# The front of a hybrid MLA and pooling block: the adaLN shift moved from the activations to the projection's outputs

### What is the reference?

```python
c_act = jax.nn.silu(c)
mod = (c_act @ w_ada + b_ada)[:, None, :]               # 1024 -> 6 x 1024
sh1, sc1, gt1, sh2, sc2, gt2 = jnp.split(mod, 6, axis=-1)

h = rmsnorm(x, g_mix) * (1.0 + sc1) + sh1
proj = h @ w_in                                         # 1024 -> 256 + 128 + 64 + 512
cq, ckv, kr, u = proj[..., :256], proj[..., 256:384], proj[..., 384:448], proj[..., 448:]
y_mla = mla_mixer(cq, ckv, kr, positions, ...)          # rmsnorm of cq and ckv, rope, 4 heads, softmax
y_pool = pool_mixer(u, w_pool, pool_scale)              # means of the last 2, 4, 8, 16 tokens, minus u, @ w_pool
x = x + gt1 * (jnp.concatenate([y_mla, y_pool], -1) @ w_o)

h = rmsnorm(x, g_ffn) * (1.0 + sc2) + sh2
x = x + gt2 * ((jax.nn.silu(h @ w_gate) * (h @ w_up)) @ w_down)
out = rmsnorm(x, g_final)
```

### Which lines change?

The shift no longer goes into the activations. `HT` holds the normalised `x` times `G1` alone, taken straight from the transposes in PSUM: ScalarE writes HI, VectorE writes LO, for 512 tokens of one block of 128 features at a time; `HTf` and GpSimd's split of it are gone from the front. The shift becomes a row `sh1 @ w_in[:, :448]` (`shift_row`), is spread over the partitions (`shift_all`), and VectorE adds it to the projection's outputs `TMO`; the pooling branch gets no shift, as a constant over the tokens falls out of the mean minus `u`. The first token of the pooling windows is scaled by its count as before.

The scale columns go to TensorE as rows and come first, in two halves. Four tiles of `x` are loaded ahead of them and the other four behind `w_in`; the projection of the first four tiles is done in two halves of the features. The rotation angles, which were computed before the first root, stand behind the second group of roots; the shift's column sums stand among the splits on VectorE. The squares for the latent norms are taken after the shift has been added. Its core:

```diff
-    DVE_CHUNKS = (2, 3, 4, 5, 10, 11)
+    DVE_CHUNKS = (0, 1, 4, 5, 10, 11)
 # SP queue
-        load_sh1(0)
-        load_ada(0)
+        load_x(0)
+        load_x(1)
         (rows, positions, frequencies)
-        load_sh1(1) ... load_ada(3), load_x(1..3), four pieces of WTMraw
+        load_x(2)
+        load_x(3)
+        load_sc1(0)
+        load_sc1(1)
+        load_wtm(0)
+        load_wtm(1)
+        load_sc1(2)
+        load_sc1(3)
+        load_wtm(2)
+        load_wtm(3)
         for t in range(4, NT):
             load_x(t)
...
-        sp.wait_ge(S["sh1_rows"], 1)
+        sp.wait_ge(S["sc1_rows"], 1)
         load_wu(0)
         load_wu(1)
+        for j in range(4):
+            load_ada(j)
+        sp.wait_ge(S["t1"], 2 * KT)
+        sp.dma_start(WPraw[:], ...)
         load_ada(4)
         load_ada(5)
 # ScalarE
+        def scaled_hi(q):
+            hf, k = divmod(q, KT)
+            act.wait_ge(S["t1"], q + 1)
+            act.wait_ge(S["modcols"], 1 if k < 4 else 2)
+            act.activation(HT[:, HI, k, half(hf)], PS[:, k % 4, :], ACT.Copy, scale=G1[:, k:k + 1]).then_inc(S["h_hi"], 1)
 # VectorE
+        def scaled_lo(q):
+            hf, k = divmod(q, KT)
+            dve.wait_ge(S["h_hi"], q + 1)
+            dve.scalar_tensor_tensor(HT[:, LO, k, half(hf)], PS[:, k % 4, :], G1[:, k:k + 1],
+                                     HT[:, HI, k, half(hf)].bitcast(F32), ALU.mult, ALU.subtract).then_inc(S["h_ready"], 1)
+        roots1(0, 4)
...
+        scale_columns(0)
+        (scaled_lo 0 to 3 with wtm_lo 0 and 1 between)
+        scale_columns(1)
+        (scaled_lo 4 to 7 with wtm_lo 2 and 3 between)
+        roots1(4, 4)
         (rotation angles)
-        for j in range(1, 4):
-            accumulate(j)
+        accumulate(0)
+        accumulate(1)
+        for q in range(KT, KT + 4):
+            scaled_lo(q)
+        accumulate(2)
+        for q in range(KT + 4, 2 * KT):
+            scaled_lo(q)
         wu_lo(0)
+        accumulate(3)
         wu_lo(1)
         accumulate(4)
+        dve.wait_ge(S["colsum"], 2)
+        (shift columns split into SHP)
         accumulate(5)
         (COS and SIN)
         dve.wait_ge(S["tm_out"], NT)
+        dve.wait_ge(S["bias_all"], B["bias_all"] + 1)
+        for i in range(4):
+            dve.tensor_tensor(TMO[:, 2 * i:2 * i + 2, 0:TM], TMO[:, 2 * i:2 * i + 2, 0:TM], shift, ALU.add).then_inc(S["tm_bias"], 1)
+        accumulate(6)
+        wu_lo(2)
+        (one root for both latent norms, then the two products)
 # TensorE
+        keep_clock(24)                       # transposes of the identity
+        scale_rows(0, 0)
+        scale_rows(0, 1)
+        turn_x1(0, 0, range(4))
+        scale_turn(0)
+        scale_rows(1, 0)
+        project(0, 0, 4)
+        scale_rows(1, 1)
+        project(1, 0, 4)
+        scale_turn(1)
+        project(2, 0, 4)
+        turn_x1(0, 4, range(4))
+        project(3, 0, 4)
+        project(0, 4, KT)
+        project(1, 4, KT)
+        turn_x1(1, 0, range(4, NT))
+        project(2, 4, KT)
+        project(3, 4, KT)
+        turn_x1(1, 4, range(4, NT))
+        for t in range(4, NT):
+            project(t, 0, KT)
+            if t == 6:
+                col_sum(0)
+        col_sum(1)
+        def shift_row():
+            pe.wait_ge(S["sh1_ready"], B["sh1_ready"] + 1)
+            for a in (HI, LO):
+                for k in range(KT):
+                    ins = pe.matmul(PS[0:2, 3, 0:TM], SHP[:, 2 * k:2 * k + 2], WTM[:, a, k, :],
+                                    start=(a == HI and k == 0), stop=(a == LO and k == KT - 1))
+            ins.then_inc(S["bias_row"], 1)
+        def shift_all():
+            pe.wait_ge(S["bias_out"], B["bias_out"] + 1)
+            pe.matmul(PS[:, 2, 0:TM], ONES[0:2, :], BROW[0:2, 0:TM], start=True, stop=True).then_inc(S["bias_all"], 1)
-        pool_group(0)
+        pool_group(0, (0,))
+        shift_row()
+        pool_group(0, (1,))
+        shift_all()
         pool_group(1)
+        pool_group(2, (0,))
         (transposes of the latents)
-        pool_group(2)
+        pool_group(2, (1,))
```

More of the change, by code:

```diff
@@ L98, in hybrid_block @@
     HTf = at("HTf", 64, [P, KT, SEQ])
-    ADA0 = at("ADA0", 32, [P, 4, 4, HALF])
     QRAW = at("QRAW", 32, [P, NT, HEADS, ROPE])
@@ L135, in hybrid_block @@
     SQUART = at("SQUART", 179, [P, NT, RH])
-    SHROW = at("SHROW", 180, [P, 2, HALF])
+    SCROW = at("SCROW", 180, [P, 2, HALF])
+    BROW = at("BROW", 182, [P, HALF])
     QH0 = at("QH0", 124, [P, HEADS, 2, HALF], F32R)
@@ L199, in hybrid_block @@
     G1 = small("G1", KT)
+    SHP = small("SHP", 2 * KT, F32R)
     G2 = small("G2", KT)
@@ L228, in hybrid_block @@
         pool_const act_silu ang_ready sin_ready trig_ready dve_step pool_step
-        ss1 rs1 xn1 t1 gt_zero acc_done sh1_rows sh1_out sh1_sum colsum modcols gt_ready rowsT
+        ss1 rs1 xn1 t1 gt_zero acc_done sc1_rows sc1_out sc1_sum colsum modcols gt_ready rowsT
         hmod h_hi h_ready wtm_hi wtm_ready tm_done tm_out tm_norm kr_ready ckv_hi ckv_ready
@@ L240, in hybrid_block @@
     sc1_in = [sem(f"sc1_in{i}") for i in range(4)]
-    sh1_in = [sem(f"sh1_in{i}") for i in range(4)]
+    ring_more = [sem(f"ring_more{i}") for i in range(4)]
     ada_in = [sem(f"ada_in{i}") for i in range(2)]
@@ L258, in hybrid_block @@
     counted_on("d_add", "tm_norm", NT)
-    counted_on("xd_part", "h_ready", NT)
-    counted_on("xd_rest", "h_hi", NT)
-    counted_on("ss3", "hmod", NT)
+    counted_on("xd_part", "h_ready", 2 * KT)
+    counted_on("xd_rest", "h_hi", 2 * KT)
+    counted_on("ss3", "hmod", 1)
+    counted_on("bias_row", "sc1_rows", 2)
+    counted_on("bias_out", "sc1_out", 2)
+    counted_on("bias_all", "sc1_sum", 2)
+    counted_on("sh1_ready", "rowsT", 1)
+    counted_on("tm_sq", "ss1", NT)
+    counted_on("tm_bias", "ang_ready", 1)
+    S["cols"] = S["hmod"]
     counted_on("rs3", "kr_ready", 1)
@@ L264, in hybrid_block @@
     counted_on("fin", "xn1", NT)
-    counted_on("fin_act", "t1", NT)
+    counted_on("fin_act", "t1", 2 * KT)
     counted_on("w12first_in", "wtm0", 16)
@@ L274, in hybrid_block @@
     N_MOD = 4 * KT
-    ring_in = [(x_in[e], 32) if e < NT else ((sc1_in + sh1_in)[e - NT], 16) for e in range(16)]
+    ring_in = [(x_in[e], 32) if e < NT else (ring_more[e - NT], 0) if e < NT + 4 else (sc1_in[e - NT - 4], 16) for e in range(16)]
     x_d = x.rearrange("b (t p) d -> (b t) p d", p=P)
@@ L288, in hybrid_block @@
     wuq_d = w_uq.rearrange("l (k p) h d -> p (l k) h d", p=P)
-    DVE_CHUNKS = (2, 3, 4, 5, 10, 11)
+    DVE_CHUNKS = (0, 1, 4, 5, 10, 11)
     N_PIECES = 2 * len(DVE_CHUNKS)
     def ada_piece(j):
-        if j < 4:
-            return ADA0[:, j], sc1_in[j], 16
         ring = ADA1 if j < 8 else ADA3
-        return ring[:, j % 2], ada_in[j % 2], 16 * ((j - 4) // 2 + 1)
+        return ring[:, j % 2], ada_in[j % 2], 16 * (j // 2 + 1)
     def ada_source(ch, kh):
@@ L406, in load_ada @@
             buf, s, _ = ada_piece(j)
-            if j == 4:
-                sp.wait_ge(S["sh1_rows"], 1)
-            if j >= 4:
+            if j == 0:
+                sp.wait_ge(S["sc1_rows"], 2)
+            if j >= 2:
                 sp.wait_ge(S["acc_done"], j - 1)
@@ L413, in _, with load_sc1, load_wtm @@
         sp.dma_start(CT[:], c.rearrange("b (p t) -> p (b t)", t=KT)).then_inc(S["c_in"], 16)
-        def load_sh1(j):
-            sp.dma_start(ADAS[:, j], ada_source(j // 2, j % 2)).then_inc(sh1_in[j], 16)
+        def load_sc1(j):
+            sp.dma_start(ADAS[:, j], ada_source(2 + j // 2, j % 2)).then_inc(sc1_in[j], 16)
+        def load_wtm(i):
+            sp.dma_start(WTMraw[:, 2 * i:2 * i + 2, :], win_d[:, 2 * i:2 * i + 2, 0:TM]).then_inc(wtm_in[i], 16)
         def load_x(t):
             sp.dma_start(X[:, t, :], x_d[t]).then_inc(x_in[t], 16)
-        load_sh1(0)
-        load_ada(0)
+        load_x(0)
+        load_x(1)
         for src, r, n in ((b_ada, 0, 48), (g_mix, ROW_MIX, 8), (g_ffn, ROW_FFN, 8), (pool_scale, ROW_POOL, 4)):
@@ L447, in load_wu @@
             sp.dma_start(WUraw[:, i % 2, LO], win_d[:, :, TM + g * P:TM + (g + 1) * P]).then_inc(wu_in[i % 2], 16)
-        sp.wait_ge(S["sh1_rows"], 1)
+        sp.wait_ge(S["sc1_rows"], 1)
         load_wu(0)
         load_wu(1)
+        for j in range(4):
+            load_ada(j)
+        sp.wait_ge(S["t1"], 2 * KT)
+        sp.dma_start(WPraw[:], w_pool.rearrange("l g c d -> c (l g) d")).then_inc(S["wp_in"], 16)
         load_ada(4)
         load_ada(5)
-        sp.wait_ge(S["t1"], NT)
-        sp.dma_start(WPraw[:], w_pool.rearrange("l g c d -> c (l g) d")).then_inc(S["wp_in"], 16)
+        sp.wait_ge(S["bias_row"], B["bias_row"] + 1)
+        sp.dma_start(WUVraw[:], w_uv.rearrange("l c h v -> c (l h) v")).then_inc(S["wuv_in"], 16)
         load_ada(6)
         load_ada(7)
-        sp.wait_ge(S["tm_done"], NT)
-        sp.dma_start(WUVraw[:], w_uv.rearrange("l c h v -> c (l h) v")).then_inc(S["wuv_in"], 16)
         sp.wait_ge(S["u_done"], 2)
```

(201 more changed lines are left out.)

### What did one profiled run look like?

The page is one execution under the profiler, slowest core; times in us unless marked ns, Lnnn a source line. Parts: engine busy times, 40 slices in busy tenths (PEclk is TensorE's granted clock), DMA queues, the critical chain, the costliest instruction groups (busy, mean ns, idle before and its releaser), DMA issues.

```text
span 1040.6 us, 12647 instructions
## 1 busy us (share of the span) xinstructions
PE 993.3 (95%) x4605; PEld 817.2 (79%) x4605; DVE 678.8 (65%) x957; ACT 447.8 (43%) x759; POOL 410.2 (39%) x306
## 2 busy tenths in 40 slices
PE   5799989999999999989999999999999999999995
PEld 0598777788888887868888888888888888888884
DVE  5848865667524689857646745745846955747867
ACT  0663246867611466632432333333334542634442
POOL 1313666499603131054544643643642300037510
PEclk9699999999899999989999999999999999999998
DMA  9903110544113242356356356255356998665523
GB/s 331 355 1 103 40 41 1 182 131 130 46 58 107 100 132 91 102 182 183 131 156 207 113 168 207 102 181 183 108 175 242 340 347 324 251 204 174 200 70 153
DMA packets 119929, 165.20 MB, mean 159 GB/s; under 512 B 8694, under 2 KB 61754, under 8 KB 119868
## 3 DMA queue, kind: packets, MB, share of 16 engines
q1 hardware_dynamic: 119868, 164.40, 47.1%
HBM read 124.26 MB, written 40.11 MB: 158 GB/s over the span
## 4 chain that ended last, share of the span: by engine, by line
PE 78%; DVE 12%; ACT 3%; issue 2%; POOL 2%; DMA 2%; SPq 2%; DVEq 0%; POOLq 0%; ACTq 0%
PE PS L2138 39%; PE PS L2172 16%; PE PS L1842 13%; PE PS L1901 4%; PE PS L2016 3%; DMA ADA<-in_w_ada 1%; PE PS L2028 1%; DVE GT L1301 1%; DVE RS L1277 1%; POOL ropeQ L731 1%; ACT PR L986 1%; DVE RT L1273 1%; PE PS L2088 1%; POOL WIN L714 1%; DVE XD L1816 1%
## 5 line engine op out<-in xcount | busy, mean ns | idle before, releaser
L2172 PE MATMUL PS<-RE 128*128 128x512 f32 x924 | 210.2, 389 | 0.0
L2172 PEld LDWEIGHTS PS<-RE 128*128 128x128 f32 x924 | 173.5, 188 | 36.4 <-issue 0.5
L1313 DVE TENSOR_TENSOR RE<-REraw,RE 128x1024 fp32r<-128x1024 f32 x77 | 107.9, 1438 | 71.8 <-ACT RE L1149 70.6
L2138 PE MATMUL PS<-HT,WS 128*128 128x512 f32 x528 | 125.8, 395 | 4.6 <-ACT U L1132 4.6
L1149 ACT ACTIVATE RE<-REraw 128x1024 fp32r<-128x1024 f32 x77 | 81.4, 1061 | 101.8 <-DMA REraw<-t_scratch 66.0
L2138 PE MATMUL PS<-HB,WS 128*128 128x512 f32 x528 | 123.2, 389 | 0.0
L2138 PEld LDWEIGHTS PS<-HT,WS 128*128 128x128 f32 x528 | 100.9, 191 | 26.1 <-issue 5.0
L2138 PEld LDWEIGHTS PS<-HB,WS 128*128 128x128 f32 x528 | 99.1, 188 | 20.6
L2138 PE MATMUL PS<-HT,W 128*128 128x512 f32 x480 | 111.7, 392 | 0.0
L2138 PEld LDWEIGHTS PS<-HT,W 128*128 128x128 f32 x480 | 90.7, 189 | 18.8
L1692 DVE TENSOR_TENSOR SG<-PS,PV 128x512 f32<-128x512 f32 x22 | 15.1, 684 | 106.7 <-PE PS L2138 106.7
(11 more groups left out here) (261 smaller groups left out, 1875.6 us busy)
## 6 DMA issues: line engine op xcount, KB each, us to landing
REraw<-h_scratch SPq DMA_DIRECT2D x77, 256.0 KB, 5.0
h_scratch<-SG SPq DMA_DIRECT2D x55, 256.0 KB, 2.4
ADA<-in_w_ada SPq DMA_DIRECT2D x12, 1024.0 KB, 8.1
TW<-in_w_down SPq DMA_DIRECT2D x22, 512.0 KB, 4.3
t_scratch<-TW SPq DMA_DIRECT2D x44, 256.0 KB, 5.0
REraw<-t_scratch SPq DMA_DIRECT2D x44, 256.0 KB, 5.2
REraw<-in_w_down SPq DMA_DIRECT2D x33, 256.0 KB, 6.2
X<-in_x SPq DMA_DIRECT2D x16, 512.0 KB, 9.1
```

Source lines behind the costliest of these rows:

```text
L1313: dve.tensor_tensor(out_, full, hi.bitcast(F32), ALU.subtract).then_inc(ready, 1)
L2138: ins = pe.matmul(PS[:, bank, :], l, r, start=fresh and z == 0, stop=z == len(terms) - 1, skip_group_check=not fresh)
L2172: ins = pe.matmul(PS[:, D_BASE[p] + j, :], RE[e][:, a, 0, tok(j)], RE[e][:, b, 1, :], start=p in (1, 2, 7) and i == 0 and x_ == 0, stop=i ...
```

### How fast was the old version?

| | before |
|---|---|
| time, median of three runs | 1040.86 us |
| the profiled execution's own time | 1042.44 us |
| its span | 1040.6 us |
| TensorE busy (matmuls) | 993.3 us, 95% of the span |
| VectorE busy | 678.8 us, 65% |
| ScalarE busy | 447.8 us, 43% |
| GpSimd busy | 410.2 us, 39% |
| mean granted TensorE clock | 0.979 |
| busy TensorE, first three slices of 26 us, in tenths | 5, 7, 9 |

### Faster or slower?

New time over old: 1.0174, so slower.

The changed kernel took 1058.2 us, the median of four runs (1057.86 to 1059.53), against 1040.24 us for the kernel before, also the median of four. The ratio is 1.0174, with a 95% interval of 1.0152 to 1.0196: slower by 18 us, where 1028 was forecast.

What follows compares the result with a forecast made beforehand. The prediction took loads to bound the front until 46 us and TensorE to set the pace behind the scores' start. A gain of 13 us there, lasting to the end, gave 1040.9 - 13 = 1028 us, range 1018 to 1038.

Steps and rivals of the forecast that it cites:

- The early start: At the kernel's front, fewer loads are needed first, so the first projection starts at 24 us, 22 us earlier.
- The projection's end: End of the projection of x on TensorE: near 77 us, 15 us earlier, paced by VectorE's splits and later work.
- Two new waits: Behind the projection, VectorE waits for the shift's column sums, then the shift row; its additions cost some 4 us more.
- The query weights' split: Split of the query weights, at 142 us before: about 13 us earlier, and the scores with it, near 169 us.
- The gain lasting to the end: Behind the scores' start TensorE sets the pace, so the 13 us gained should last to the end.
- The way to the other side: Gaps in TensorE's early work keep its clock at 0.50, shift waits delay latents and weights' split: about 1046 us; slower 0.07.

### Why was the prediction wrong?

**The main cause of the 18 us.** The change starts the projection 16 us earlier, and all of that is gone before the projection ends, 12.4 us of it by the change's own instruction order on VectorE; then the latents' norms, behind the shift's way and a moved split, take 18 us more than before. Of the 18 us, 8 return when the rotation angles alone go from behind the second roots into a stretch where VectorE idles (1050.1 us for 1058.2); 10.7 with the shift sums behind the splits too (1046.6); 16.3 with the shift's way to the outputs left out besides (1040.9). These microseconds go by the ratios to the kernel before, which took 1040.2 us beside the changed kernel and 1038.1 beside the three others. The remaining 1.8 us are within what the split of the third pooling weights holds up, which stands ahead of the latents' norms: moved behind them together with a sum, with everything else undone, it gives back 4.4 us, and the kernel ends 0.25% below the one before, at 1036.6. As that kernel leaves out the shift, it shows the cause and is no faster kernel of the whole block.

**The early start, forecast at 24 us.** The mechanism was right: loads bound the front, and fewer are needed first. It was mis-sized by some 3 to 6 us: the first six matmuls stood at 27.4, the next at 29.7, and from there TensorE was busy with the projection and the second scale rows in turn. The first scale rows on TensorE alone took 7.0 us before any transpose.

**The projection's end, forecast at 77 us: the step that failed.** The prediction named roots, angles and three sums ahead of the second four tiles (two stand ahead, the third among their splits) and still gave 15 us of gain. The end came at 94.8, 3 us later than before. It took VectorE's low busy share in the old projection (0.62 of 5 us) for room that the new work would fill. VectorE runs its instructions in order, and in the new order its idle stretch lies ahead of the second scale columns (8.1 us) and of ScalarE's splits (4.4 us), while the angles stand after it. So it idled from 30 to 43 us with little between and made TensorE idle for nearly all of 60 to 71. With angles and shift sums moved the projection ended at 82.4: of the 17.8 us by which the forecast missed, 12.4 were this order, and the other 5.4 are about what the projection's start was late (29.7 for 24). The Trainium skill, PSUM — Partial Sum Buffer, "Engine vs sequencer instructions", calls the queues of ScalarE, VectorE and GpSimd strict FIFO; the trace agrees, with 7.4 us of angles whose inputs had landed by 8 us and which yet did not start before 54.5. Moved ahead of the second scale columns, they ran at 30.1.

**Two new waits that the filled idle time was to outweigh.** The prediction named both and priced the additions at 4 us (4.08 measured). It did not add up the rest: from the projection's end to the end of the latents' norms it took 36.4 us in place of 18.0. It named half a pooling group ahead of the shift row, but a second half stands ahead of the spreading, and from the last tile to the spread row the chain took 15.3 us. Leaving out the shift brought back 5 us at first, because the third pooling weights were the next to wait for; with the norms ahead of these the shift's way was worth 11 us. The changed order also moved a sum and that split, 6.3 us, ahead of the norms; before they stood behind.

**The query weights' split, forecast about 13 us earlier than 142, and the scores near 169.** They came at 159 and 201. In all five kernels of the changed front that keep the split of the third weights ahead of the norms, the scores start 69.6 to 69.8 us after the norms end, so whatever delays the norms delays everything. With that split behind the norms it was 73.3 and 74.0 us, so there only a part of what the norms gained lasted.

**The gain lasting to the end.** That held, with the sign turned: behind the start of the scores little differs (the span less the scores' start is 858.5 us before and 855.4 after), and 18.9 us at the scores became 15.8 in the spans of the two profiled executions, and 18 in the medians.

**The way to the other side.** Early gaps would keep TensorE's clock at 0.50, and the two waits would put the latents and the weights' split later: the prediction gave this 0.07 and about 1046 us. Its first half did not come: the granted clock stayed at 1.00 through the early gaps and fell to 0.50, the lower of its two levels, only once TensorE had idled from 60. Its second half, latents and weights later than now because of the two waits for the shift, did. The chance was far too small, as both losses could be read in kind from the order of the instructions in the diff.

### What carries over to other kernels?

Idle time of an in-order engine can only be filled by work that stands ahead of the wait that makes it: before counting on it, place each moved block in that engine's order and look for what it waits on and who waits behind it. When a front is started earlier, follow the one milestone that the rest hangs on (here the end of the latents' norms) and price everything the change puts ahead of it. After undoing one wait, expect the next in the order to take its place; here three stood in a row.

### What did the runs show of the hardware?

VectorE and GpSimd held each other up, in turns. In the changed kernel's trace (timelines of VectorE and of GpSimd) two of VectorE's splits beside two of GpSimd's window sums (WIN), which the second fence shows together and then the later one alone:

```profile
139.52 2.90 DVE L1334 TENSOR_TENSOR WU<-WUraw,WU 128x1024 fp32r<-128x1024 f32 x1 [2.83 <-POOL WU L683]
142.35 2.87 DVE L1334 TENSOR_TENSOR WP<-WPraw,WP 128x512 fp32r<-128x512 f32 x1
```

```profile
139.45 5.22 POOL L720 TENSOR_TENSOR WIN<-WIN 128x1024 f32<-128x1024 f32 x2
...
141.42 3.24 POOL L720 TENSOR_TENSOR WIN<-WIN 128x1024 f32<-128x1024 f32 x1
```

With GpSimd idle the first split took 1.22 us (at 76.7 in the same kernel, on other weights) and the second 0.69 us (in the kernel that leaves out the shift and has the norms ahead of the third weights' split). A window sum that was not held up took 1.89 us, as the one at 139.45 did. The Trainium skill, SBUF — State Buffer, "Who interferes with whom", says that a VectorE instruction with two SBUF inputs contends with a GpSimd instruction that reads SBUF, and calls the port pair that they share an exclusive lock. The times agree: the first split ends 1.1 us after the first window sum, and the second split 0.6 us after the second, each about its own time alone.
